# Attention outputs of the second map copied out of PSUM by ScalarE instead of VectorE

## What was changed

In the diagonal unit's step VectorE copies only bank 4 (map 0). ScalarE copies bank 5 (map 1), in front of the exponential of the step in which the second half of the group's last values is computed; it waits for those values, and, for the buffer, until the difference and the coefficients of the block before the last have been formed. The copies have a semaphore each, and TensorE and the coefficients wait for both.

```diff
@@ TensorE, values_ready
                 if kp == 0 and q >= 1:
-                    pe.wait_ge(d_oev, 2 * q)
+                    pe.wait_ge(d_oev, q)
+                    pe.wait_ge(d_oev1, q)
@@ ScalarE
+            def take_map_1(u):
+
+                h, sg, kp = UNITS[u]
+                n, half = 8 * h + sg // 2, sg % 2
+                act.wait_ge(d_pv, u + 1)
+                if half == 0 and n >= 2:
+                    act.wait_ge(d_od, 4 * n - 4)
+                    act.wait_ge(d_c, 3 * n - 3)
+                act.copy(out=osv[n % 2][:, 2 * half:2 * half + 2, 1, :],
+                         in_=ps[5][:, 0:258].rearrange("p (t x) -> p t x", x=129)).then_inc(d_oev1, 1)
...
             for s in range(NS):
+                if 3 <= s < NS + 3 and DIAG[s - 3]:
+                    take_map_1(s - 3)
                 act.wait_ge(d_qk, s + 1)
...
+            take_map_1(NS - 1)
@@ VectorE, take_o
-                for m in range(2):
-                    dve.tensor_copy(out=osv[n % 2][:, 2 * half:2 * half + 2, m, :],
-                                    in_=ps[4 + m][:, 0:258].rearrange("p (t x) -> p t x", x=129)).then_inc(d_oev, 1)
+                dve.tensor_copy(out=osv[n % 2][:, 2 * half:2 * half + 2, 0, :],
+                                in_=ps[4][:, 0:258].rearrange("p (t x) -> p t x", x=129)).then_inc(d_oev, 1)
@@ VectorE, coefficients
-                dve.wait_ge(d_oev, 4 * n + 4)
+                dve.wait_ge(d_oev, 2 * n + 2)
+                dve.wait_ge(d_oev1, 2 * n + 2)
```

More of the change, by code:

```diff
@@ L925, in diff_stage @@
     d_c, d_od, d_ss, d_pow, d_on, d_y = (sem("d_" + n) for n in ("c", "od", "ss", "pow", "on", "y"))
-    d_ph, d_jp = sem("d_ph"), sem("d_jp")
+    d_ph, d_jp, d_oev1 = sem("d_ph"), sem("d_jp"), sem("d_oev1")
     NP, NPRO, NQ = 4, 12, 4
```

## The program it belongs to

```python
def diff_causal_attention(q, k, v, lam):
    # q,k: (B,H,2,S,64); v: (B,H,S,128); lam: scalar
    for j in range(S_ // Q_BLOCK):
        lo, hi = j * Q_BLOCK, (j + 1) * Q_BLOCK
        s = jnp.einsum('bhmqd,bhmkd->bhmqk', q[:, :, :, lo:hi], k[:, :, :, :hi]) * scale
        mask = jnp.arange(hi)[None, :] <= jnp.arange(lo, hi)[:, None]
        p = jax.nn.softmax(jnp.where(mask, s, -jnp.inf), axis=-1)
        pd = p[:, :, 0] - lam * p[:, :, 1]
        outs.append(jnp.einsum('bhqk,bhkd->bhqd', pd, v[:, :, :hi]))
...
    od = rmsnorm(od, dnorm_g) * (1.0 - lam_init)
    y_d = od * silu(z_d)
```

## Where the time went without the edit

| | us |
|---|---|
| median of 3 runs (1457.5 to 1527.02) | 1458.7 |
| profiled execution, its own time | 1458.77 |
| its span, slowest core (cores: 1443.2 to 1457.2) | 1457.2 |
| busy: TensorE matmul | 1296.2 (89%) |
| busy: ScalarE | 941.6 (65%) |
| busy: VectorE | 749.5 (51%) |
| stretch 400 to 1115 us (attention): TensorE, ScalarE, VectorE busy | 642.1, 541.7, 282.2 of 715 |

### Profiler output for the unedited kernel

One profiled execution on the slowest core, in us unless ns is written; L12 is line 12 of the kernel. 1 busy time (PEld: TensorE's weight loads), 2 busy tenths in 40 slices (PEclk: granted clock), 3 DMA queues, 4 the chain that ended last, 5 costly groups with the idle time before them and its releaser, 6 DMA issues. The chain is left out here.

```text
span 1457.2 us, 48657 instructions; the slowest of 8 cores (1443.2 to 1457.2 us)
## 1 busy us (share of the span) xinstructions
PE 1296.2 (89%) x18336; PEld 877.8 (60%) x18336; DVE 749.5 (51%) x2158; ACT 941.6 (65%) x1551; POOL 315.2 (22%) x464
## 2 busy tenths in 40 slices
PE   3899799988689999899988999979987999999997
PEld 2455355555467777678776877767764444544543
DVE  3654378898454333543325433354323655666664
ACT  3553488887267888678875878767794543544542
POOL 6642188888300000110001000010012000000000
PEclk9999899999899999999998999999998999999999
DMA  9961000032000000100001100030032423443323
GB/s 207 240 168 46 1 2 2 2 38 23 2 2 3 3 3 11 17 10 3 3 10 17 11 3 3 3 31 3 3 29 46 90 87 117 145 130 118 115 82 107
DMA packets 72625, 70.56 MB, mean 48 GB/s; under 512 B 30288, under 2 KB 64208, under 8 KB 72400
## 3 DMA queue, kind: packets, MB, share of 16 engines
q1 hardware_dynamic: 39120, 52.34, 11.2%
q0 software_dynamic: 33280, 15.10, 9.0%
HBM read 65.75 MB, written 16.78 MB: 57 GB/s over the span
## 5 line engine op out<-in xcount | busy, mean ns | idle before, releaser
L1251 ACT ACTIVATE pt<-psw 128x1024 bf16<-128x1024 f32 (+1 forms) x544 | 529.1, 1001 | 164.0 <-PE psw L1155 148.2
L1170 PE MATMUL psw<-V,pt 64*128 64x129 bf16 x8448 | 365.0, 219 | 39.7 <-DVE osb L1289 27.2
L1170 PEld LDWEIGHTS psw<-V,pt 64*128 64x128 bf16 x8448 | 299.8, 95 | 79.0 <-issue 74.2
L1102 PE MATMUL psw<-hT,shared 64*128 64x512 bf16 x1392 | 272.4, 379 | 16.1 <-DVE ydT L1334 10.5
L1155 PE MATMUL psw<-qd,shared 64*128 64x256 bf16 (+1 forms) x2176 | 221.7, 270 | 15.0 <-issue 5.6
L1059 POOL TENSOR_TENSOR dsm<-dsm,dmhalf 128x4 f32<-128x4 f32 x32 | 32.4, 1014 | 684.9 <-DVE dsm L1321 684.9
L1155 PEld LDWEIGHTS psw<-qd,shared 64*128 64x128 bf16 x2176 | 118.6, 95 | 65.5 <-issue 25.0
L1105 PE MATMUL psw<-shared,hT 64*128 64x128 bf16 x1856 | 141.2, 219 | 0.0
L370 PE MATMUL psw<-hT,wm_bf 128*128 128x512 bf16 x512 | 124.8, 388 | 3.3 <-ACT shared L646 1.2
L1505 PE MATMUL psw<-hT,shared 128*128 128x512 bf16 x496 | 119.1, 384 | 0.0
L1105 PEld LDWEIGHTS psw<-shared,hT 64*128 64x128 bf16 x1856 | 113.5, 95 | 0.0
(11 more groups left out here) (212 smaller groups left out, 2098.7 us busy)
## 6 DMA issues: line engine op xcount, KB each, us to landing
hT<-x SPq DMA_DIRECT2D x32, 512.0 KB, 6.0
out<-hT SPq DMA_DIRECT2D x32, 512.0 KB, 3.3
shared<-w_in POOLq DMA_DIRECT2D x24, 256.0 KB, 4.4
kT<-x SPq DMA_DIRECT2D x9, 512.0 KB, 6.5
zs<-x SPq DMA_DIRECT2D x8, 512.0 KB, 6.7
scr<-x SPq DMA_DIRECT2D x8, 512.0 KB, 7.0
vc<-x SPq DMA_DIRECT2D x7, 512.0 KB, 7.6
shared<-w_kv POOLq DMA_DIRECT2D x8, 256.0 KB, 10.0
```

The costliest lines, as they stand in the source:

```text
L1102: return pe.matmul(o[:], lhsT=wd[r, c, :], rhs=hT[r, c, b * 512:(b + 1) * 512], start=start, stop=stop, skip_group_check=True)
L1170: x = pe.matmul(ps[4 + m][:, 129 * t:129 * (t + 1)], lhsT=ptb[u % NP][r, m, at:at + 128], rhs=V1b[h % 2][r, 2 * kp + i, :], start=not seco ...
L1251: act.activation(out=ptb[s % NP][:, :, 0:w], in_=pair(s)[:, :, 0:w], func=AF.Exp).then_inc(d_exp, 1)
```

## On the chip

The edit hardly moved the run time (-0.48%).

The changed kernel took 0.9952 of the time of the kernel before (95% interval 0.9929 to 0.9974), measured in the same rounds: 1449.8, 1450.7 and 1452.0 us against a median of 1457.3 us, about 7 us less. The plain median of its six runs, 1506.3 us, holds three runs in which the cores of a die had a clock of 0.80 to 0.88 against 0.97 on the other, which says nothing of the kernel. The profiled execution took 1450.7 us; its slowest core has a span of 1449.1 us.

A forecast was written before the change was run, and what follows sets the result against it. The prediction took TensorE to set the attention stage's pace, with ScalarE close behind. A gain of 10 us less 2 given back made some 8 us, to 1451 us, with a range of 1442 to 1463 us.

The forecast's parts named there:

- The term for the gain: TensorE's 30 waits at group boundaries: at most the second copy, 0.33 us each, 10 us; 8 us after 2 given back.
- That TensorE sets the pace, that ScalarE follows closely and that its idle time takes the copies: Attention stage: ScalarE's 64 added copies, 0.38 us each, 24 us in all, fit into its 148.2 us of waiting for scores.
- That most of this waiting stood right behind a boundary: ScalarE's 148.2 us of waiting for scores: most stands right behind a group boundary, where TensorE also runs projection work.
- That the gain is 0.33 us in each of 30 waits, 10 us, and 8 us with 2 given back: TensorE's waits for the PSUM copies, 27.2 us in 30 places: each shortens by at most the second copy (0.75 less 0.42).
- That VectorE is late with its copies, so that no more comes back: Boundary shown: values ended at 701.54, VectorE's copies began at 702.55 behind projection evacuations; TensorE's wait falls from 1.41 to about 1.1 us.
- That a little is given back where the exponential behind the copy comes late: ScalarE's exponential behind its new copy: its lateness, with some waits shorter than the copy, takes 2 us off the 10.
- The strongest way to the other side: ScalarE's copy ahead of the exponential: where ScalarE sets the pace it loses 0.35 + 0.38 us; a third of 64 boundaries, 15 us, 1466 us.
- That the clock stays as it is: TensorE's clock: its shorter waiting time was thought to leave the clock unchanged; no size given.

## Looking back

### Why the prediction was right, and which term was off

The prediction was 1451 us, within 2%, in a range of 1442 to 1463 us. The kernel took 1449.8 to 1452.0 us, 0.9952 of the time before (0.9929 to 0.9974); a second set of runs gave 0.9940 (0.9916 to 0.9964). The time, the direction and the cause held. The term for the gain was mis-sized in two ways that all but cancelled; that the number came out this close is in part luck.

Main cause of the outcome: TensorE may write a new group's values only when the outputs of the old group have been copied out of two PSUM banks. VectorE made the two copies one behind the other in 0.76 us. Now ScalarE makes one beside it, and both are done after 0.45 us. Over 62 boundaries the next values start 9.3 us earlier in sum (78.7 to 69.4 us behind the old ones), and TensorE's listed waits for the copies fell from 27.2 to 21.7 us. That it is this and not VectorE's smaller load was shown by giving VectorE an operation of 0.36 us on constants in place of the copy: the values started as early as in the changed kernel (waits of 22.7 us against 22.6 at the 32 boundaries where TensorE had waited; 27.8 us before), and the time was 0.9963 of before (0.9943 to 0.9984).

- That TensorE sets the pace, that ScalarE follows closely and that its idle time takes the copies: right. ScalarE's copies took 375 ns where 0.38 us was estimated, 24.0 us in all, and its waits for scores fell from 148.2 to 110.9 us. That most of this waiting stood right behind a boundary holds loosely: on one core some three fifths of it lay within 3 us of a group's last values.
- That the gain is 0.33 us in each of 30 waits, 10 us, and 8 us with 2 given back: this is the term that was mis-sized. Where TensorE had waited, it was mostly 0.23 us at a boundary, and 5.4 us in sum over 32 boundaries, three of which came later. The change gives TensorE two waits in place of one, and the second, though long satisfied in most places, is a queue instruction of its own that costs 0.11 us behind the late one. With that wait added to the kernel before, TensorE's wait at a boundary where no engine was late went from 0.54 to 0.65 us and the kernel took 1.0061 of the time before (1.0028 to 1.0095); with both engines counting on one semaphore and a single wait it was 0.21 us, the full 0.33 us less, and the 32 boundaries gained 8.5 us, what the sum had for them. So the step that was off is that the second wait was put at nothing; it took some 3 us.
- The other half of the same mistake: boundaries without a listed wait were counted as worth nothing. Thirty of them gave 3.9 us, because there too the new values had started 0.15 us behind the copies, with TensorE at work on scores until then. Together 5.4 and 3.9 are 9.3 us where the sum had 8; the measured times say 4 to 10 us less.
- That VectorE is late with its copies, so that no more comes back: right where it was read, but not the rule. VectorE began over 0.2 us behind the old values at 13 of 62 boundaries. At the boundary that was read, VectorE began its copy behind two evacuations, and the wait went from 1.41 to 1.19 us and not to nothing.
- That a little is given back where the exponential behind the copy comes late: the kind was right. With ScalarE's cost alone in the kernel before, three boundaries came 0.47 us later, 1.4 us in sum, since VectorE waited to mask a late exponential; the time was 1.0021 (0.9996 to 1.0045).
- The strongest way to the other side, 0.73 us lost at a third of the boundaries, did not come about: three of 62 came later, by 0.22 to 0.27 us each with the gain counted in.
- That the clock stays as it is: not quite. The mean granted clock was 0.973 and 0.974 in the two sets of runs with the change, against 0.976 and 0.977 in two sets of the kernel before. On average over the cores the attention stage became 7.3 us shorter in one profiled execution (703.8 to 696.5) and 5.8 us in another (to 698.0), less than the 9.3 us of the boundaries. With both engines counting on one semaphore the clock was 0.978, so a shorter wait does not lower it as such. Why it moved is open.

### What to carry to other kernels

When one engine empties two banks in a row and another engine has idle time right behind the producer, give it the second bank: the release comes one copy earlier, however little the busy shares say. Let both engines count up one semaphore, or put the wait that is released last behind the other; a second wait behind the late one took a third of the gain (0.11 of 0.33 us) wherever TensorE stood waiting. One count is sound only if the sum cannot be reached by one engine running ahead; here it cannot, since neither can copy a next group before TensorE has passed the wait for this one. Price such a change over all places where the release stands, since those whose wait is too short to be listed can hold as much as the listed ones.

### What the runs showed of the hardware

A wait of TensorE for a count that is already reached cost 0.11 us when it stood behind the wait that was released last: the next matmul started 0.25 us behind the copy instead of 0.15, in the changed kernel and in the kernel before with one such wait added. In the trace each is an instruction of 51 ns in TensorE's queue. The Trainium skill (Perfetto Trace Analysis, Identifying Dependency Chains) says that instructions that wait on several engines may have semaphore instructions inserted ahead of them. The trace agrees that such waits stand ahead of the instruction: 63 for the 63 boundaries at the one wait of the kernel before, and 63 at each of the two after the change.

Two copies of VectorE back to back took 0.76 us, not twice 0.42, so that moving one away saves 0.33 us and not 0.42. ScalarE's and VectorE's copies out of neighbouring banks did not slow each other by more than a few ns: 375 and 425 ns side by side, against 421 ns for VectorE's before; ScalarE's alone was not run.
